# Expert activations turned in 32x32 blocks on VectorE, five lead transfers issued earlier, and the last two expert turns swapped

**Profile.** The page is one execution under the profiler, slowest core; times in us unless marked ns, Lnnn a source line. Parts: engine busy times, 40 slices in busy tenths (PEclk is TensorE's granted clock), DMA queues, the critical chain, the costliest instruction groups (busy, mean ns, idle before and its releaser), DMA issues.

```text
span 1140.8 us, 21118 instructions
## 1 busy us (share of the span) xinstructions
PE 1100.7 (96%) x9437; PEld 606.5 (53%) x9438; DVE 309.3 (27%) x536; ACT 233.6 (20%) x361; POOL 9.5 (1%) x53
## 2 busy tenths in 40 slices
PE   7889999999999899999999999999999999999988
PEld 5556999998688445344343353343343343433436
DVE  4664544444642515001100110100210101001053
ACT  3363444443522612000000000000000000000033
POOL 3000000000000000000000000000000000000000
PEclk9979999999999999999999999999999999999999
DMA  9806555555312309999999999999999999999951
GB/s 335 304 1 208 199 184 186 187 184 182 111 75 74 148 1 372 415 389 316 415 420 419 417 420 419 417 419 397 417 419 419 417 419 419 417 420 419 417 213 39
DMA packets 114024, 343.61 MB, mean 301 GB/s; under 512 B 7757, under 2 KB 30858, under 8 KB 113930
## 3 DMA queue, kind: packets, MB, share of 16 engines
q1 hardware_dynamic: 113930, 342.22, 76.6%
HBM read 341.15 MB, written 1.05 MB: 300 GB/s over the span
## 4 chain that ended last, share of the span: by engine, by line
PE 92%; DVE 4%; DMA 2%; ACT 1%; issue 0%; SPq 0%; DVEq 0%; ACTq 0%
PE ps L1958 34%; PE ps L2009 13%; PE ps L1666 6%; PE ps L1668 6%; PE ps L1667 6%; PE ps L2014 4%; PE ps L1636 4%; PE ps L1815 2%; DMA wring<-in_w_exp_down 1%; PE ps L1982 1%; PE ps L1937 1%; PE ps L2027 1%; PE ps L1527 1%; PE ps L1797 1%; PE ps L1740 1%; PE ps L1549 1%
## 5 line engine op out<-in xcount | busy, mean ns | idle before, releaser
L1958 PE MATMUL ps<-wring,xg 128*32 128x512 f32 (+1 forms) x4704 | 417.1, 502 | 1.5 <-DVE e_h L1368 1.5
L1958 PEld LDWEIGHTS ps<-wring,xg 128*32 128x32 f32 x4704 | 156.4, 110 | 241.6 <-issue 197.6
L2009 PE MATMUL ps<-wring,ehT 128*32 128x512 f32 x1408 | 167.0, 593 | 1.6 <-DMA wring<-in_w_exp_down 1.0
L1666 PE MATMUL ps<-dn_high,w_high 128*128 128x256 f32 x352 | 99.7, 283 | 0.0
L1668 PE MATMUL ps<-dn_high,w_low 128*128 128x256 f32 x352 | 99.6, 283 | 0.0
L1667 PE MATMUL ps<-dn_low,w_high 128*128 128x256 f32 x352 | 99.6, 283 | 0.0
L1124 DVE TENSOR_TENSOR w_low<-ring,w_high 128x2048 fp32r<-128x2048 f32 x36 | 82.3, 2291 | 60.0 <-ACT w_high L695 60.0
L2009 PEld LDWEIGHTS ps<-wring,ehT 128*32 128x32 f32 x1408 | 45.7, 110 | 97.1 <-issue 92.2
L829 ACT COPY ehT<-ps 128x384 f32<-128x384 f32 (+1 forms) x24 | 10.5, 439 | 364.9 <-PE ps L1982 276.0
L1380 DVE COPY ehT<-ps 128x384 f32<-128x384 f32 (+3 forms) x24 | 10.8, 450 | 262.6 <-PE ps L1982 201.7
L695 ACT CAST w_high<-ring 128x2048 fp32r<-128x2048 f32 x36 | 68.1, 1901 | 30.3 <-PE ps L1668 30.3
(11 more groups left out here) (311 smaller groups left out, 990.1 us busy)
## 6 DMA issues: line engine op xcount, KB each, us to landing
wring<-in_w_exp_gu SPq DMA_DIRECT2D x128, 1024.0 KB, 17.6
wring<-in_w_exp_down SPq DMA_DIRECT2D x88, 1024.0 KB, 16.3
wring<-in_w_exp_gu SPq DMA_DIRECT2D x64, 768.0 KB, 14.3
ring<-in_w_ffn_gu SPq DMA_DIRECT2D x44, 512.0 KB, 5.0
ring<-in_w_ffn_down SPq DMA_DIRECT2D x11, 1024.0 KB, 4.8
ring<-in_w_ple_gate SPq DMA_DIRECT2D x4, 1024.0 KB, 4.8
ring<-in_w_q_b SPq DMA_DIRECT2D x4, 1024.0 KB, 4.8
ring<-in_w_o_b SPq DMA_DIRECT2D x4, 1024.0 KB, 4.9
```

Of the source, the lines that this page charges most:

```text
L1666: pe.matmul(out, high_l, high_r, start=first, stop=False)
L1958: return pe.matmul(ps[32 * quarter:32 * quarter + 32, bank, c0:c0 + 2 * nf * P], xg[:, member(n), k, 32 * b:32 * b + 32], w[:, :, f * P:(f ...
L2009: ins = pe.matmul(ps[32 * q:32 * q + 32, 3, :], turned(g, 2 * u + r, b, nb), w[:, r, half * 512:(half + 1) * 512], start=(g == 0 and u == ...
```

**Starting point.**

| | before |
|---|---|
| time, median of 3 runs | 1141.82 us |
| span of the profiled execution | 1140.8 us |
| TensorE matmuls busy | 1100.7 us (96%) |
| VectorE busy | 309.3 us (27%) |
| ScalarE busy | 233.6 us (20%) |
| gate-up matmuls (L1958) | 417.1 us in 4704 records |
| down matmuls (L2009 and L2014) | 167.0 and 60.4 us |
| read from HBM | 341.15 MB |
| issue to landing of a 1 MB gate-up unit | 17.6 us (median) |

**Reference program.**

```python
def moe_swiglu(x, w_router, w_gu, w_down):          # x: 256 tokens x 1024
    logits = xt @ w_router
    top_vals, top_idx = lax.top_k(logits, 2)
    gates = jax.nn.softmax(top_vals, axis=-1)
    combine = jnp.sum(one_hot(top_idx, 8) * gates[..., None], axis=1)
    for e in range(8):
        gu = xt @ w_gu[e]                           # 1024 x 5632
        g, u = gu[..., :2816], gu[..., 2816:]
        y = y + combine[:, e:e+1] * ((silu(g) * u) @ w_down[e])   # 2816 x 1024
    return y
```

**Modification.** The transposes on TensorE and their copies go. One VectorE instruction turns all 32x32 blocks of the product in SBUF; so that the blocks come out where the down matmuls read them, the gate-up matmuls take their weight columns in runs of 32, and the third group takes one matmul of 384 columns in place of a full one and a half-filled one of 256 each. The turned buffer is written anew only when the down matmuls that read it have counted. Five of the nine late lead transfers are issued when their places in SBUF are free, ahead of the end of the output projection. In the order of turns the last two change places: the sixth now has three tiles and the last has two, with the experts' ranks moved likewise.

```diff
@@ -48,8 +48,8 @@
 SLOTS = 96
-TILES = (3, 2, 3, 3, 2, 3, 2, 3)
-TURN_RANK = (0, 5, 1, 2, 6, 3, 7, 4)
+TILES = (3, 2, 3, 3, 2, 3, 3, 2)
+TURN_RANK = (0, 5, 1, 2, 6, 3, 4, 7)
 FIRST = E - 1
...
@@ -384,6 +384,14 @@
         return at + (0 if kind == "lead" else len(LEAD))
+
+    def chunk_cols(g):
+
+        return 32 * GROUPS[g][1]
+
+    def by_tile(buf, g, nb):
+
+        return buf[:, 0:nb * chunk_cols(g)].rearrange("p (b c) -> p b c", b=nb)
 
@@ -484,8 +492,14 @@
             expert_dma(sp_, "lead", "gu", 1, k, FIRST)
+        sp_.wait_ge(zm_done, G)
+        for k in (3, 4):
+            expert_dma(sp_, "lead", "gu", 0, k, FIRST)
+        sp_.wait_ge(oB_ready, G)
+        for k in (5, 6, 7):
+            expert_dma(sp_, "lead", "gu", 0, k, FIRST)
         sp_.wait_ge(o_b_ready, NT)
-        for k in range(KD):
+        for k in range(3):
             expert_dma(sp_, "lead", "gu", 0, k, FIRST)
@@ -815,18 +829,7 @@
             used(kind, "gu", g, n - 1 if kind == "body" and g < 2 else n)
-            if g < 2:
-                act.activation(e_silu[:, 0:2 * nb].rearrange("p (b c) n -> p b (c n)", b=nb), ps[:, 0:nb, 0:256], ACT.Silu).then_inc(e_silu_done, 1)
-            else:
-                act.activation(e_silu[:, 0:nb, :], ps[:, 0:nb, 0:P], ACT.Silu)
-                ins = act.activation(e_silu[:, nb, :], ps[:, 0, 256:256 + P], ACT.Silu)
-                if nb == 3:
-                    ins = act.activation(e_silu[0:64, 4, :], ps[0:64, 1, 256:256 + P], ACT.Silu)
-                ins.then_inc(e_silu_done, 1)
-
-        def turned_low(g, n, nb):
-            act.wait_ge(e_T, n * 3 + (g + 1))
-            act.copy(ehT[:, 0:nb, :].rearrange("p i n -> p (i n)"), ps[:, 5, 0:nb * P]).then_inc(e_T_low, 1)
+            act.activation(by_tile(e_silu, g, nb), ps[:, 0:nb, 0:chunk_cols(g)], ACT.Silu).then_inc(e_silu_done, 1)
 
@@ -840,7 +843,6 @@
             silu(0, n, "lead", nb)
-            turned_low(0, n, nb)
             pick_turned(n, nb)
@@ -853,11 +855,9 @@
 
-            turned_low(1, n, nb)
             silu(2, n, "alone", nb)
...
                 gate_highs(p, range(0, 4), True)
-            turned_low(2, n, nb)
             if p is not None:
@@ -865,12 +865,9 @@
             nb, nb2 = TILES[n], TILES[n + 1]
-            turned_low(1, n, nb)
             silu(2, n, "body", nb)
-            turned_low(2, n, nb)
             silu(0, n + 1, "body", nb2)
             result_high(n, "body", nb)
-            turned_low(0, n + 1, nb2)
             pick_turned(n + 1, nb2)
@@ -1364,20 +1361,23 @@
             dve.wait_ge(e_silu_done, n * 3 + (g + 1))
-            if g < 2:
-                dve.tensor_tensor(e_h[:, 0:2 * nb].rearrange("p (b c) n -> p b (c n)", b=nb), e_silu[:, 0:2 * nb].rearrange("p (b c) n -> p b (c n)", b=nb),
-                                  ps[:, 0:nb, 256:512], ALU.mult).then_inc(e_act_done, 1)
-            else:
-                dve.tensor_tensor(e_h[:, 0:nb, :], e_silu[:, 0:nb, :], ps[:, 0:nb, P:2 * P], ALU.mult)
-                ins = dve.tensor_tensor(e_h[:, nb, :], e_silu[:, nb, :], ps[:, 0, 256 + P:512], ALU.mult)
-                if nb == 3:
-                    ins = dve.tensor_tensor(e_h[0:64, 4, :], e_silu[0:64, 4, :], ps[0:64, 1, 256 + P:512], ALU.mult)
-                ins.then_inc(e_act_done, 1)
-
-        def turned_high(g, n, nb):
-            dve.wait_ge(e_T, n * 3 + (g + 1))
-            c = nb * P if g < 2 else (P + 64 if nb == 3 else P)
-            dve.tensor_copy(ehT[:, nb:, :].rearrange("p i n -> p (i n)")[:, 0:c], ps[:, 6, 0:c]).then_inc(e_T_high, 1)
+            if not (g == 0 and isinstance(n, int) and n == 0):
+                dve.wait_ge(e_turned, n * 3 + g)
+            c = chunk_cols(g)
+            dve.tensor_tensor(by_tile(e_h, g, nb), by_tile(e_silu, g, nb), ps[:, 0:nb, c:2 * c], ALU.mult).then_inc(e_act_done, 1)
+
+        def block_turn(g, n, nb, kind):
+
+            dve.wait_ge(e_act_done, n * 3 + (g + 1))
+            if g:
+                c = used_count(kind, "down", g - 1)
+                dve.wait_ge(e_used, EUNITS * n + c if isinstance(n, int) else n * EUNITS + c)
+            elif not isinstance(n, int):
+                dve.wait_ge(e_used, n * EUNITS)
+            elif n:
+                dve.wait_ge(e_used, EUNITS * (n - 1) + used_count("body", "down", 2))
+            c = nb * chunk_cols(g)
+            dve.transpose(ehT[:, 0:c], e_h[:, 0:c]).then_inc(e_turned, 1)
 
@@ -1399,11 +1399,11 @@
 
-            turned_high(1, n, nb)
+            block_turn(1, n, nb, "alone")
             product(2, n, nb)
...
                 gate_lows(range(0, 4))
-            turned_high(2, n, nb)
+            block_turn(2, n, nb, "alone")
             if main:
@@ -1412,18 +1412,18 @@
             nb, nb2 = TILES[n], TILES[n + 1]
-            turned_high(1, n, nb)
+            block_turn(1, n, nb, "body")
             product(2, n, nb)
...
                     gathered(n + 1, half, nb2)
-            turned_high(2, n, nb)
+            block_turn(2, n, nb, "body")
             product(0, n + 1, nb2)
...
             add_expert(n, n)
-            turned_high(0, n + 1, nb2)
+            block_turn(0, n + 1, nb2, "body")
             if n + 2 in PAIRS or n + 2 == E - 1:
@@ -1437,7 +1437,7 @@
         product(0, 0, TILES[0])
-        turned_high(0, 0, TILES[0])
+        block_turn(0, 0, TILES[0], "lead")
         turn_picks(1)
@@ -1458,7 +1458,7 @@
                         product(0, n, 3)
-                        turned_high(0, n, 3)
+                        block_turn(0, n, 3, "lead")
                         product(1, n, 3)
@@ -1952,55 +1952,25 @@
                     pe.wait_ge(e_act_done, n * 3 + g)
-                first, last = k == 0, k == KD - 1
-
-                def part(quarter, b, f, nf, bank, c0, start):
-                    return pe.matmul(ps[32 * quarter:32 * quarter + 32, bank, c0:c0 + 2 * nf * P], xg[:, member(n), k, 32 * b:32 * b + 32],
-                                     w[:, :, f * P:(f + nf) * P], start=start, stop=last, skip_group_check=True)
-
-                if g < 2:
-                    for b in range(nb):
-                        for j in range(4):
-                            ins = part(j, b, 2 * j, 2, b, 0, first)
-                else:
-                    for b in range(nb):
-                        for j in range(4):
-                            part(j, b, j, 1, b, 0, first)
-                    for b in range(nb):
-                        for j in range(2):
-                            ins = part((2 * b + j) % 4, b, 4 + j, 1, b // 2, 256, False)
+                cols = w.rearrange("p s (r j i) -> p s r j i", j=4, i=32)
+                for b in range(nb):
+                    for j in range(4):
+                        ins = pe.matmul(ps[32 * j:32 * j + 32, b, 0:2 * chunk_cols(g)], xg[:, member(n), k, 32 * b:32 * b + 32],
+                                        cols[:, :, :, j, :], start=(k == 0), stop=(k == KD - 1))
                 ins.then_inc(e_used, 1)
 
-        def turn(g, n, nb):
-            pe.wait_ge(e_act_done, n * 3 + (g + 1))
-            if not (g == 0 and isinstance(n, int) and n == 0):
-                pe.wait_ge(e_T_low, n * 3 + g)
-                pe.wait_ge(e_T_high, n * 3 + g)
-                if g == 0:
-                    pe.wait_ge(e_added, n * 2)
-            for i in range(2 * nb if g < 2 else nb + 1):
-                ins = pe.transpose(ps[:, 5 + i // nb, (i % nb) * P:(i % nb + 1) * P], e_h[:, i, :], ident[:])
-            if g == 2 and nb == 3:
-                ins = pe.transpose(ps[:, 6, P:P + 64], e_h[0:64, 4, :], ident[0:64, 0:64])
-            ins.then_inc(e_T, 1)
-
         def turned(g, f, b, nb):
 
-            if g < 2:
-                i, col = 2 * b + f % 2, 32 * (f // 2)
-            elif f < 4:
-                i, col = b, 32 * f
-            else:
-                i, col = nb + b // 2, 32 * (2 * (b % 2) + f - 4)
-            return ehT[:, i, col:col + 32]
+            return by_tile(ehT, g, nb)[:, b, 32 * f:32 * f + 32]
 
...
                 if u == 0:
-                    pe.wait_ge(e_T_low, n * 3 + (g + 1))
-                    pe.wait_ge(e_T_high, n * 3 + (g + 1))
+                    pe.wait_ge(e_turned, n * 3 + (g + 1))
+                    if g == 0 and not (isinstance(n, int) and n == 0):
+                        pe.wait_ge(e_added, n * 2)
                 end = g == 2 and u == 2
@@ -2043,18 +2013,13 @@
             turn_pick(n, nb)
-            gate_up("lead", 1, n, nb, range(0, 4))
-            turn(0, n, nb)
-            gate_up("lead", 1, n, nb, range(4, KD))
+            gate_up("lead", 1, n, nb)
 
...
             down(kind, 0, n, nb)
-            gate_up(kind, 2, n, nb, range(0, 4))
-            turn(1, n, nb)
-            gate_up(kind, 2, n, nb, range(4, KD))
+            gate_up(kind, 2, n, nb)
             down(kind, 1, n, nb)
-            turn(2, n, nb)
             down(kind, 2, n, nb)
...
```

(19 more changed lines are left out.)

**Forecast.** From 470 us on the kernel was taken as bound by the expert weights' transfers, with TensorE nearly full as well. The sum was 1141.8 - 4 - 5 - 2 = 1131 us, range 1124 to 1138 us.

**Outcome.** The edit saved 0.55% of the run time.

The changed kernel takes 1136.55 us (median of 8 runs, 1132.28 to 1138.95) against 1142.21 us before (8 runs, 1139.61 to 1144.82). The ratio is 0.9945, with a 95% interval from 0.9929 to 0.9960, so the gain is 4.6 to 8.1 us, 5.7 us by the medians.

What follows compares the result with a forecast made beforehand.

Steps and rivals of the forecast that it cites:

- The head start of the transfers: Before 541 us, under the first expert: TensorE loses two transpose groups and part of the third group; queue gains about 4 us.
- The early transfers: Five early transfers take 5 MB (12.5 us) out of the queue; credited with nothing, since the next loads wait for TensorE's releases.
- The trailing of TensorE at the end: With two tiles last, TensorE should finish some 2 us behind the last landing near 1100.4 us: about 4 to 5 us gained.
- The shorter cast, subtraction and scatter: At the end, one cast, one subtraction and half of the scatter are left out: an estimated 2 us.
- The later savings on TensorE, some 25 us: After the first expert's stretch, TensorE's later savings, some 25 us, only turn into waits for data.
- The way to the other side: Runs of 32 columns slow the gate-up matmuls (417 us) by a tenth: about 1150 us; chance of slower 0.08.
- The block transpose of the last group: Ahead of the last down group, the block transpose stays exposed, as the transposes were; no size given.

**Why the prediction came out as it did.**

The forecast was 1131 us, 11 us of gain in three terms: 4 us for the head start of the transfers, 5 us for the end of TensorE, 2 us for less work behind it. Measured were 5.7 us (interval 4.6 to 8.1), inside the range of 1124 to 1138 us but near its upper end, with about half the gain forecast. The main cause of the gain: the first expert's turn holds back the weight transfers until TensorE frees their places, the change shortens that work by 3.65 us, and with two tiles in the last turn TensorE ends 2.0 us behind the last landing in place of 5.0 us. Work put back into that first turn shows the one side (7.8 us added there moved the next turn's loads by 7.9 us and the time by 6.2 us; the same work in the fifth turn cost nothing, and the two kernels are 7.9 us apart). Taking back the swap of the last two turns shows the other (1140.77 us in place of 1136.55 us).

**The head start of the transfers: forecast 4 us, measured 3.65 us at the second turn.** The prediction counted two transposes of 0.87 us and the third group at 384 columns, which is 3.5 us, rounded up. That group was forecast at 15.8 us and took 15.7 us, against 17.6 us with two matmuls of 256 columns. With the old transposes and the old third group left in, the head start is gone (88.54 us from the first down load to the second turn's, as before).

**The early transfers: forecast nothing, measured nothing, for a partly different reason.** Without them the time is 1136.8 us. The prediction said that the next loads wait for TensorE's releases. The first of them waits for the turn order, which VectorE finishes at 450.4 us before and 452.3 us after; only the loads behind it wait for releases. Emptying the queue sooner made that one wait longer: 19.6 us, against 12.4 us without the early transfers.

**The trailing of TensorE at the end: forecast 4 to 5 us, 5 in the sum, measured 3.0 us.** The forecast put the last landing before the change near 1100.4 us, by the median of 16.3 us of all down loads. The last load took 18.1 us and landed near 1101.7 us, so TensorE trailed by 5.0 us and not by 6. It now trails by 2.0 us, as forecast.

**The shorter cast, subtraction and scatter: forecast 2 us, measured 1.0 us.** From the cast to the end it was 34.05 us (1106.75 to 1140.8) and is 33.03 us (1101.37 to 1134.4). The cast and subtraction gave 0.5 us (from the cast's start to the scatter's, 2.06 us before and 1.53 us now). The scatter is halved, but VectorE adds the first tile of tokens as soon as its half is done, and the next step waits for that: another 0.5 us (2.56 and 2.11 us from the scatter's start to the next step's).

**What was left out.** Counted from the first down load, the last landing comes 4.3 us earlier (the head start of 3.65 us grows a little on the way), TensorE trails it by 3.0 us less, and 1.0 us is saved behind: 8.3 us in the one pair of traces. By the medians it is 5.7 us. In this pair the changed kernel sends its first down load 1.9 us later, an offset that stands at 95 us already. Another 0.3 us is lost outside the profiled span, which is shorter than the time by 2.4 to 2.5 us in the runs of the changed kernel and by 2.0 to 2.2 us in those of the kernel before. With both, 6.1 of the 8.3 us are left. The first 450 us, which the change hardly touches, varied by 3.2 us between the seven traces of this study, and that variation is in every time. Most of it goes with the granted clock of TensorE, which between 250 and 350 us was 1.00 in the two traces with the earliest first load (450.05 and 450.18 us) and 0.97 in the other five. Two kernels that end in the same way, the one without early transfers and the one with work added in the fifth turn, took 1136.8 and 1134.86 us, 5.8 and 7.7 us under their runs of before. How much of the later start the median execution has stays open, and with it what remains down to 5.7 us.

**The later savings on TensorE, some 25 us: forecast to become waits, only in part true.** Waits for expert weights rose from 1.0 to 15.0 us. But with the swap, the early transfers and the old transposes the kernel took 1140.28 us, with no such wait, and the transfers starved between 1020 and 1040 us (354 GB/s in place of 419). Two three-tile turns in a row need the shorter work. And with the new transposes but three tiles last, TensorE waited 6.92 us ahead of the last down matmuls and began them at a granted clock of 0.52. So the swap and the block transposes support each other. From these runs their shares are 1.9 us for the swap with early transfers but old transposes and 3.1 us for the block transposes with the single matmul of the third group, with early transfers but no swap (ratios 0.9983 and 0.9973), against 6.3 us together (0.9945); their intervals are too wide to call the remainder of 1.3 us shown by the times.

**The way to the other side did not happen.** The fear was that weights in runs of 32 columns slow the gate-up matmuls. They cost nothing: 593 ns per record of 512 columns before and after. The block transpose of the last group is exposed for 0.86 us, as forecast.

**What to carry to other kernels.**

When transfers and TensorE are both full, ask at each stage which of the two waits for the other's release: in this kernel TensorE's work was worth its time where a load waited for the place it frees, and behind the last landing. A constant dose of extra work, put first here and then there, tells such stages apart, where a busy share of 100% did not. Issuing loads earlier is worth nothing if the load behind them waits for something else. At the end of a stream that the transfers bound, give the last step the least work per byte, so that little is left to do after the last landing.

**What the runs showed of the hardware.**

A wait for data just ahead of the end has a price of its own. In the changed kernel TensorE waits 10.95 us for the last turn's first down unit, and its granted clock is then 0.53 of full speed from 1084 to 1089 us, so mostly at the 1.2 GHz level; from 1089 to 1098 us it is 1.00. The first four units, in one row, take 9.5 us, where four such units of another two-tile turn take 7.05 us at a clock of 1.00. There it costs little, because the last two units wait for their landings anyway (0.31 and 0.51 us). With three tiles in the last turn the same happens after 6.92 us of waiting (0.52), and the first down unit takes 4.8 us in place of 2.6; TensorE ends 7 us behind the transfers, where it was 5.0 us before the change, when the wait was 1.0 us and the clock 1.00 from 1080 us on. The Trainium skill, in TensorE: Matmul & The Clock Gate, section HAM oscillation — how this bites in real kernels, describes matmul stretches that start at half rate because a wait for a transfer came before them; these windows agree.

VectorE's block transpose of float32 took 0.97 us for 768 columns and 0.58 us for 384, about the time of the product on the same shape (0.95 and 0.55 us). The Trainium skill says, in VectorE: DVE Perf Modes, The three transpose paths, that VectorE turns 32x32 blocks only and not a full 128x128; no run here tries anything but blocks. The change is laid out for that, with the weight columns taken in runs of 32, and needs neither PSUM nor a copy.
